# A decoder layer on 8 cores: layer-norm weight and bias of the first stage moved behind the turn, onto ScalarE, low parts onto VectorE, the turns of x between the projections

**Profiler page.** One profiled execution on the slowest core, in us unless ns is written; L12 is line 12 of the kernel. 1 busy time (PEld: TensorE's weight loads), 2 busy tenths in 40 slices (PEclk: granted clock), 3 DMA queues, 4 the chain that ended last, 5 costly groups with the idle time before them and its releaser, 6 DMA issues. The chain is left out here.

```text
span 1219.9 us, 11782 instructions; the slowest of 8 cores (1196.2 to 1219.9 us)
## 1 busy us (share of the span) xinstructions
PE 781.4 (64%) x4534; PEld 653.6 (54%) x4534; DVE 803.7 (66%) x1392; ACT 212.2 (17%) x377; POOL 361.4 (30%) x238
## 2 busy tenths in 40 slices
PE   3669999999899999999999989796000000000001
PEld 1669888886688888888888756575000000000000
DVE  6991100111456776767767698488798989989778
ACT  1444212122312121211212143111010010100000
POOL 3572333124000010100101010067636558366300
PEclk9877788899899999999999999999555555555556
DMA  7628331340431313213131499779999999999994
GB/s 240 212 92 270 139 131 42 104 138 20 145 100 54 110 44 139 81 67 113 44 138 60 159 295 341 263 254 316 335 344 335 334 345 341 339 334 339 335 341 163
DMA packets 38811, 243.87 MB, mean 200 GB/s; under 512 B 4801, under 2 KB 9185, under 8 KB 9441
## 3 DMA queue, kind: packets, MB, share of 16 engines
q0 software_dynamic: 18432, 134.23, 32.3%
q1 hardware_dynamic: 16626, 107.05, 26.3%
q10 hardware_dynamic: 3696, 1.84, 0.7%
HBM read 242.03 MB, written 1.06 MB: 199 GB/s over the span
## 5 line engine op out<-in xcount | busy, mean ns | idle before, releaser
L1910 PE MATMUL bank<-acc,both 128*64 128x512 f32 x8 | 5.3, 818 | 358.8 <-DVE acc L2026 358.8
L1910 PEld LDWEIGHTS bank<-acc,both 128*64 128x64 f32 x8 | 1.4, 188 | 362.0 <-issue 361.3
L336 PE MATMUL bank<-act_hi,w_hi 128*128 128x512 f32 x384 | 171.3, 446 | 2.1 <-PEq L175 2.1
L336 PE MATMUL bank<-act_lo,w_hi 128*128 128x512 f32 x384 | 164.9, 429 | 0.0
L336 PE MATMUL bank<-act_hi,w_lo 128*128 128x512 f32 x384 | 164.7, 429 | 0.0
L345 PEld LDWEIGHTS bank<-act_own,w_raw 128*128 128x128 f32 x768 | 126.2, 206 | 15.4 <-issue 1.7
L345 PE MATMUL bank<-act_own,w_raw 128*128 128x64 f32 (+1 forms) x768 | 120.5, 275 | 1.3 <-PEq L175 1.3
L1673 POOL TENSOR_TENSOR inv_norm<-sq_sum,half_neg 128x5 f32<-128x5 f32 x8 | 9.6, 1202 | 345.0 <-DVE sq_sum L1441 345.0
L305 POOL TENSOR_TENSOR w_lo<-w_raw,w_hi 128x2048 fp32r<-128x2048 f32 (+1 forms) x18 | 75.4, 4188 | 67.6 <-ACT w_hi L298 67.5
L336 PEld LDWEIGHTS bank<-act_hi,w_hi 128*128 128x128 f32 x384 | 76.9, 200 | 15.8 <-issue 6.3
L2026 DVE SCALAR_TENSOR_TENSOR acc<-w_raw,weights,acc 128x2048 f32<-128x2048 f32 x35 | 82.2, 2348 | 1.0
(11 more groups left out here) (351 smaller groups left out, 1876.9 us busy)
## 6 DMA issues: line engine op xcount, KB each, us to landing
w_raw<-in_w_gdn SPq DMA_DIRECT2D x32, 1024.0 KB, 9.1
w_raw<-in_w_att SPq DMA_DIRECT2D x16, 1024.0 KB, 10.8
w_raw<-in_w_out SPq DMA_DIRECT2D x12, 1024.0 KB, 10.4
w_raw<-in_w_mem_kv SPq DMA_DIRECT2D x8, 1024.0 KB, 10.5
w_raw<-in_peer_wq SPq DMA_DIRECT2D x6, 1024.0 KB, 15.7
act_lo_raw<-in_w_out SPq DMA_DIRECT2D x4, 1024.0 KB, 11.4
act_lo_raw<-in_peer_wq SPq DMA_DIRECT2D x4, 1024.0 KB, 15.8
act_hi_raw<-in_peer_wq SPq DMA_DIRECT2D x4, 1024.0 KB, 18.4
```

Of the source, the lines that this page charges most:

```text
L336: mm = pe.matmul(out, w, x, start=(m == 0), stop=(m == SPLIT_MM - 1))
L1910: pe.matmul(bank[0:OWN, 4 + d, :], core.both[:, 0:OWN], cols(acc, d), start=True, stop=True).then_inc(s_folded, 1)
```

**Old kernel.**

| | us |
|---|---|
| median of 3 runs | 1219.03 (1216.6 to 1219.58) |
| the profiled execution | 1221.57 |
| its span, core 4, the slowest | 1219.9 |
| spans of the others | 1196.2 (core 6) to 1219.4 (core 3) |
| TensorE busy in the span | 781.4 (64%) |
| VectorE busy | 803.7 (66%) |
| ScalarE, GpSimd busy | 212.2, 361.4 |
| mean granted clock of TensorE (share of 2.4 GHz) | 0.804 to 0.812 on cores 0 to 5, 0.833 and 0.828 on cores 6 and 7 |
| bytes read | 242 MB, 199 GB/s over the span |

**Computes.**

```python
def layer_norm(x, w, b):
    mu = jnp.mean(xf, axis=-1, keepdims=True)
    var = jnp.mean(jnp.square(xf - mu), axis=-1, keepdims=True)
    return (xf - mu) * lax.rsqrt(var + LN_EPS) * w + b
...
m = layer_norm(mem, ln_mem_w, ln_mem_b)          # mem: 256 x 2048
mk, mv = jnp.split(m @ w_mem_kv, 2, axis=-1)     # 2 x 4 heads x 128
...
h = layer_norm(x, ln_emb_w, ln_emb_b)            # x: 512 x 2048
proj = h @ w_in                                  # q, k, v, z, gates of all heads
```

**Change tried.** What it does:

- `constants` is no phase any more: GpSimd runs it at the head of `embed`, beside SP's first loads.
- VectorE only normalizes a row tile, `(x - mean) * rstd` in one instruction. Weight and bias wait until the tile is turned: there they are one number for each partition, and ScalarE applies both as it reads PSUM, twice for each chunk: once into a plain f32 ring `turned` of four places, once into the high part. All four vectors come as one load of 32 KB.
- VectorE takes low part = ring minus high part, for mem and x, and the low parts of all weight units too. GpSimd keeps the six powers.
- TensorE turns by chunk of 128 features and not by row tile: mem two chunks to a bank, x one chunk (4 blocks, one from each x tile) to a bank; all 16 chunks of x come in four groups of four between p1 and p5, after all four x tiles are normalized.
- Rows of padding are no longer zero. `clear_edges` sets to zero the three rows ahead of each block of 64 that is not real, for the convolution; in `attention` the turned values `svt` are multiplied by `real` (4 activations in place of one), in `delta_net` beta is (one more instruction of 128 x 32).
- The own rows are turned back from `act_own` by TensorE between p5 and p6 (16 turns) and copied into `h1` by VectorE; `h_kept` is gone both ways.
- There are four row buffers and three for weights. The first unit of `attention` is split in `embed`.

```diff
-EARLY = RAW - 4
+EARLY = RAW - 3
...
 class LayerNorm:
+    def normalize(self, dve, n, x, signal):
+        dve.wait_ge(self.s_rstd, n + 1)
+        dve.tensor_scalar(x, x, self.mean_var[:, m, 0:1], self.rstd[:, m, :], ALU.subtract, ALU.mult).then_inc(signal, 1)
...
 # embed, SP
+            load_rows(0)
+            load_rows(1)
+            sp.dma_start(params[:, :, :], dram["ln_columns"]...).then_inc(s_params, 16)
             core.load_unit(sp, 0)
-            load_rows(MB)
+            load_rows(2)
+            load_rows(3)
             core.load_unit(sp, 1)
...
+            sp.wait_ge(s_mem_turned, MEM_PAIRS)
+            load_rows(4)
+            load_rows(5)
+            for c in range(2, UNITS_MEM):
                 core.load_unit(sp, c)
+            sp.wait_ge(s_turned, KD)
             for c in range(UNITS_MEM, UNITS_MEM + RAW):
                 core.load_unit(sp, c)
...
 # embed, TensorE
+            def turn(k):
+                if k >= BANKS:
+                    pe.wait_ge(s_x_hi, k - BANKS + 1)
+                for b in range(TB):
+                    mm = pe.transpose(x_bank(k)[:, b * P:(b + 1) * P], row(MB + b)[:, k * P:(k + 1) * P], core.ident[:, :])
+                mm.then_inc(s_turned, 1)
...
             project(0)
+            project(1)
+            pe.wait_ge(s_mem_hi, KD)
+            pe.wait_ge(s_normed, len(tiles))
+            for c in range(2, 6):
+                for k in range(4 * (c - 2), 4 * (c - 1)):
+                    turn(k)
                 project(c)
+            turn_own()
+            project(6)
+            project(7)
...
 # embed, ScalarE
+            def x_parts(k):
+                act.wait_ge(s_turned, k + 1)
...
+                    act.wait_ge(s_x_lo, k - RING + 1)
+                    act.wait_ge(s_own, k - RING + 1)
+                act.activation(x_y(k), x_bank(k), ACT.Identity, scale=weight(W_EMB, k), bias=weight(B_EMB, k)).then_inc(s_y, 1)
+                act.activation(core.act_hi[:, k, :], x_bank(k), ACT.Identity, scale=weight(W_EMB, k), bias=weight(B_EMB, k)).then_inc(s_x_hi, 1)
...
 # embed, VectorE
+            statistics(0)
+            statistics(1)
+            normalize(0)
+            normalize(1)
+            statistics(2)
+            mem_low(range(0, 4))
+            normalize(2)
+            mem_low(range(4, 8))
+            core.split_lo(dve, 0)
+            mem_low(range(8, KD))
+            statistics(3)
+            normalize(3)
+            core.split_lo(dve, 1)
+            statistics(4)
+            statistics(5)
+            normalize(4)
+            normalize(5)
+            for c in range(2, 6):
+                core.split_lo(dve, c)
+                x_low(range(4 * (c - 2), 4 * (c - 1)))
+            clear_edges()
+            core.split_lo(dve, 6)
+            keep_own()
+            core.split_lo(dve, 7)
+            core.split_lo(dve, FIRST)
```

More of the change, by code:

```diff
@@ new lines, in embed @@
+        ln = LayerNorm(core, ctx, "ln_in", len(tiles))
+        s_filled, s_cut = sem("const_filled"), sem("const_cut")
+        s_params, s_real, s_chain = sem("params_loaded"), sem("real_loaded"), sem("dve_chain")
+        s_row, s_normed = [sem(f"rows_loaded{r}") for r in range(len(rows))], sem("rows_normed")
+        s_mem_turned, s_mem_y, s_mem_hi, s_mem_lo = (sem("mem_" + n) for n in ("turned", "weighed", "high", "low"))
+        s_turned, s_y, s_x_hi, s_x_lo = (sem("x_" + n) for n in ("turned", "weighed", "high", "low"))
@@ L558, in project @@
                 core.project_split(pe, out_bank(c), c, mem_hi, mem_lo)
-            pe.wait_ge(s_mem_weight, 16)
-            for d in range(DB):
-                mm = pe.matmul(core.bank[:, d, :], core.ones[0:1, :], mem_weight_row[:, d * COLS:(d + 1) * COLS], start=True, stop=True)
-            mm.then_inc(s_spread, 1)
-            for n in range(MB):
-                turn(n)
-            project(0)
-            for c in range(1, UNITS_MEM):
-                project(c)
-                if c <= TB:
-                    turn(MB + c - 1)
@@ L616, in statistics @@
             def statistics(n):
-                kind, b = tiles[n]
-                dve.wait_ge(s_row[n % SLOTS], 16 * (n // SLOTS + 1))
-                which = ln if kind == "x" else ln_mem
-                which.statistics(dve, chain, b, row(n))
-                which.variance(dve, chain, b)
-            def low_parts(n):
-                for q in range(4):
-                    u = 4 * n + q
-                    dve.wait_ge(s_t_hi, u + 1)
-                    hi, lo = slots(n, q)
-                    dve.tensor_tensor(lo, blocks(turned(n, q)), hi.bitcast(F32), ALU.subtract).then_inc(s_t_lo, 1)
@@ L644, in finish @@
-            def finish(b):
-                dve.wait_ge(s_real, 16)
-                dve.wait_ge(s_bias, 32)
-                dve.wait_ge(ln.s_weighed, b + 1)
-                dve.scalar_tensor_tensor(out=row(MB + b), in0=bias, scalar=real[:, b:b + 1], in1=row(MB + b),
-                                         op0=ALU.mult, op1=ALU.add).then_inc(s_normed, 1)
+                dve.wait_ge(s_row[n % len(rows)], 16 * (n // len(rows) + 1))
+                ln.statistics(dve, chain, n, row(n))
+                ln.variance(dve, chain, n)
@@ L852, in take_turned @@
                 act.wait_ge(s_svt, s + 1)
-                act.activation(svt[:, :, :], blocks(SVT_PS), ACT.Copy).then_inc(s_svt_sb, 1)
+                for j in range(TB):
+                    ins = act.activation(svt[:, j, :], blocks(SVT_PS)[:, j, :], ACT.Copy, scale=core.real[:, j:j + 1])
+                ins.then_inc(s_svt_sb, 1)
                 act.wait_ge(s_probt, s + 1)
                 act.activation(prob_t[:, :, :], PROBT_PS, ACT.Copy).then_inc(s_probt_sb, 1)
-            core.split_hi(act, unit(0, U_SK))
             core.split_hi(act, unit(0, U_SV))
@@ L2092, in build @@
         core = Core(nc, ctx, dram)
-        constants(core)
         with ExitStack() as act_ctx:
```

316 lines of the change are left out of this document (131 added, 185 removed).

**Outcome.** Run time went down by 1.0%.

On the chip on which both kernels were first timed, the changed kernel takes **1205.35 us** in the median of 4 runs (1204.12 to 1206.47), the kernel before 1219.3 (1216.6 to 1219.89, 4 runs): a ratio of 0.990, interval 0.987 to 0.993. The forecast was 1205.0.

A forecast was written before the change was run, and what follows sets the result against it. `embed` was taken as bound by rows made ready on three engines in turn. Gains 7.5 (first projection) + 7.5 (to end of p7) - 1 (clock) = 14: 1221.6 to 1207.6, median 2.5 lower, 1205.0; range 1196 to 1214.

The forecast's parts named there:

- First product: Start of the first projection in `embed`: at 33.8 us (30.7 with the lower ScalarE pace) against 41.26, 7.5 us earlier.
- The new wait ahead of the first x turn: In `embed`, TensorE idle 3.7 us until all four tiles are normalized, at 49.9 us.
- p0 and p1: First two projection products of `embed`: 12.4 us with a half-clock start, p1 ending at 46.2 us.
- The turn behind it: First turn of x in `embed`, after TensorE's idle wait: at half clock, 3.5 us.
- p2: Third projection product of `embed`, after the first x turn: starts at low clock, 6.1 us.
- The period: In `embed`, one x turn plus one product: 8.75 us at 0.81 clock, TensorE setting the pace over ScalarE's 7.5.
- the own turn: Turn of the own rows in `embed`: waits about 1.1 us for `clear_edges`, plus 2.1 for 16 turns.
- rival 1: ScalarE sets the pace in `embed`: activations of 512 take 0.95 to 1.0 us, period 9.9, time 1213; chance 0.12.
- The clock: The 0.81 stretch, about 77 to 237.5 us: 2.9 us lost if its end stays, none if it moves; 1 taken.
- 2: Low clock comes back in `attention` and `delta_net`, where padded rows carry the bias: 30 us, so 1235; chance 0.09.
- 4: The start of `embed` gains nothing: x tiles or weights arrive late and push all turns back; about 1218, chance 0.05.
- 3: Slow cores are spared the low clock, as core 6 was: 24 us less, 1181; chance 0.05.

**Why the prediction was right, and where not.**

- **First product.** Loads at 0.80 (forecast 0.8), statistics at 7.48 and 11.64 (7.6, 11.3), first turn at 17.80 (17.5), pitch of ScalarE on 256 numbers 0.45 to 0.47 (0.46, the upper end), first product at 34.16 (33.8). The choice of the upper end was right; the normalize took 1.34, within 1.3 to 1.5.
- **The new wait ahead of the first x turn.** At the right place, for the right reason, and mis-sized: 2.2 us for 3.7, and 1.7 to 3.1 on the 24 cores of three profiles. The last normalize ended when forecast (48.60 + 1.35, against 49.9), but p1 ended at 47.9, not 46.2: p0 and p1 took 13.7 us, not 12.4, with half clock up to 38.4 and, on this core, 0.81 from about 45 us on.
- **The turn behind it: this step was wrong.** I gave it 3.5 us at half clock. In the two rows of core 1 it and the next turn take 2.0 at 0.81:

```profile
50.10:52.10 2.00, 2.00 (x16) 2.00 (x16) 2.00 (x1) 1.25 (x3) 0.00 (x0) 0.81 0.00 0
...
58.70:60.75 2.05, 2.05 (x19) 2.05 (x17) 0.65 (x1) 1.82 (x2) 0.00 (x0) 0.81 0.03 4
60.80:67.20 6.40, 6.40 (x50) 6.40 (x49) 3.10 (x8) 5.67 (x9) 0.00 (x0) 0.81 0.43 164
```

  The length of the gap does not decide it. On seven of the 24 cores of three profiles the first x turn does run at half clock, some 3 to 4 us long, behind gaps of 2.2 to 3.1 us, and on seventeen it doesn't, behind 1.7 to 3.0; in the kernel before, on core 4, gaps of 2.1, 3.0, 5.0 and 1.7 us were each followed by it. Core 3 with a gap of 2.9 us, and then core 2 with one of 2.8, from the execution above, have the same 25 turns and matmuls in 4.37 and 3.00 us:

```profile
48.60:53.00 4.40, 4.37 (x25) 4.40 (x26) 3.69 (x5) 3.70 (x6) 0.00 (x0) 0.61 0.29 69
```

```profile
49.50:53.00 3.50, 3.00 (x25) 2.80 (x26) 3.18 (x4) 2.50 (x4) 0.00 (x0) 1.00 0.00 0
```

  So half clock was to be given a chance and not taken as certain. The 1.5 us won on the turn and the 1.5 on the wait make up for p0 and p1 (1.3 late), the first product (0.4 late) and p2 at 6.45 for 6.1: that the end of the stage came where forecast is in part luck, of errors that cancel.
- **The period.** 8.5 us, from the copy at 58.92 to that at 67.43, against 8.75; the own turn waited 1.1 on this core, as forecast, and 2.2 on core 4 in the profile on E, at full clock. End of the stage: 102.58, against 117.91; forecast were 15.0 us, measured 15.3, in the mean of eight cores also 15.3 (116.7 to 101.4).
- **ScalarE, rival 1.** Its pitch on 512 is 0.66 (forecast 0.68, rival 0.95 to 1.0), so it fell:

```profile
61.01 0.77 ACT L568 ACTIVATE turned<-bank,ln_params 128x512 f32<-128x512 f32 x1
61.67 0.78 ACT L569 ACTIVATE act_hi<-bank,ln_params 128x512 fp32r<-128x512 f32 x1
62.33 0.79 ACT L568 ACTIVATE turned<-bank,ln_params 128x512 f32<-128x512 f32 x1
```

- **The clock.** I took 1 us of loss; none came (1102.0 and 1101.6). But the stretch did not move as I had it, by nothing or by 15 us: its end came 33 us earlier on two cores and some 20 on six. On core 1 that should give back 18 x 0.19 = 3.4 us, an estimate from the two ends; the half clock behind the stage, 4 us longer, takes some 1.5 of it, and the remainder is open. That the rest came out even is luck. The Trainium skill (TensorE: Matmul & The Clock Gate, Seeing it yourself) has the limit hold while the load lasts. The trace disagrees again: behind 204 us TensorE was busy 90.65 of 93 us, at 0.96 in the mean.
- **Rivals.** 2 fell (no second stretch; non-zero padding harmless). 4 fell. 3 is real: on D and E 6 of 23 executions were spared, at 1189.6 to 1197.7, where I had 1181 and 5 in 100. What I missed is its mirror: the kernel before is spared too, and more often. I read one execution with two spared cores of eight as the kernel's nature and not as a draw; the gain in the time of the slowest core hangs on that draw, 14 us on A, none on D and E. The 1205.35 so close to 1205.0 is also A's: by core the gain is 15 to 18 us there (with few cores of before) and 11 to 13 on D and E.
- **What the experiments leave open.** The early start, the fewer loads and the low parts on VectorE, each undone by itself, cost 3.5, 3.5 and 15 us, more than the 12 to 13 of the whole change; the third edit also gives GpSimd more than it had before, so these are no shares of the gain. That weight and bias moved behind the turn was not undone by itself; its share is read from the waits, not shown by a run.

**What to carry to other kernels.**

Where a stage waits for rows that several engines make ready in turn, fewer passes and a bias and scale in the copy out of PSUM can shorten it (here they came as one bundle with the rest), and the work taken off GpSimd counts twice: once for itself, once for what it did to VectorE. In the kernel before, the four instructions of line 410 on one column took 13.2 us on core 4; with seven low parts back on GpSimd the stage took 10 to 12 longer. A kernel's time as the slowest of eight cores mixes its work with a lottery of the clock: compare cores of equal granted clock, and a mark inside the kernel such as the start of the next stage. Put dense products, not light ones, behind the gap of TensorE between two stages: it took the half clock away on every core looked at.

**What the runs showed of the hardware.**

- The stretch at 0.81 takes cores in pairs, not a die. In one execution of the kernel with three more loads, from 140 to 160 us on cores 1 and then 2, which share a die:

```profile
140.00:160.00 20.00, 19.90 (x115) 16.22 (x113) 1.93 (x8) 2.90 (x10) 4.06 (x2) 1.00 0.68 211
```

```profile
140.00:160.00 20.00, 20.00 (x113) 17.76 (x112) 0.00 (x0) 4.15 (x9) 4.52 (x1) 0.81 0.45 161
```

  Core 0 was at 1.00 and core 3 at 0.81. The Trainium skill (TensorE: Matmul & The Clock Gate, Seeing it yourself) has the whole die go down; the rows speak against it. A stretch costs a core some 20 us (low less full cores in the table: 17.6 to 21.5 in the rows of before and of after).
- Activations with column operands last longer one after another, 0.77, 0.78, 0.79, up to 0.82 us in a row of eight, while each begins 0.66 behind the last: the pitch is the cost, the duration isn't.
- At full clock the changed stage ends only 2 us earlier than at 0.81 (99.3 and 99.9 on E and D, against 101.4 on A): TensorE then has gaps. On core 4 of the kernel after on chip E, from 47 us to the table load (columns as in the earlier trace rows), it is busy 43.6 of 51.7 us:

```profile
47.00:98.70 51.70, 43.57 (x375) 42.12 (x373) 34.22 (x48) 34.82 (x45) 1.57 (x1) 1.00 0.57 186
```
